# The first tile alone through merge, norms and first router heads, and eight modulation pairs between the heads of the mLSTM

## What was changed

Two new sequences, `by_tile` and `second_tile`, take the place of the merge, norms and first two router units of stream 0 in layer 0 and of the latent stream in layer 1. The first tile goes through the merge alone (`tm`, one bank for a unit); the second tile's four merge units stand between the first tile's norms; the first tile's router units 0 and 1 follow (`tr`), with the second tile's post-norm between, then the first picks. The second tile's second norm and its router units 0 and 1 stand among the first seven slots. The units of `w_out` and the first two of `w_q` are fetched once for each tile. The bias of the merge has a place of its own (`bout`). Of layer 1's twelve modulation pairs, pairs 4 to 11 leave the slots of tile 3 and stand in the mLSTM of the latent stream: two after `mk1`, two after `head1`, two after `head2`, two after `og`, and the last two sums after `head3`. The modulation is stored in DRAM in three parts and read back from there as before.

```diff
--- before.py
+++ after.py
...
@@ -113,12 +116,28 @@
             for c in range(4):
                 o += mods[1 + c] + pieces[4 + c]
             o += [("msum", 0, MODS - 1)]
-        return o + [("chanc", 0, s), ("chans", 0, s), ("chan", 0, s)] + parts("merge", 4, 0, s) + norm("post", 0, s) + norm("y", 0, s) + router(0, s)[:4]
+        o += [("chanc", 0, s), ("chans", 0, s), ("chan", 0, s)]
+        if s == 0:
+            return o + by_tile(0, 0)
+        return o + parts("merge", 4, 0, s) + norm("post", 0, s) + norm("y", 0, s) + router(0, s)[:4]
+
+    def by_tile(l, s):
+
+        a, b = 2 * s, 2 * s + 1
+        o = parts("tm", 4, l, a)
+        for x, y in zip(("posts", "postn", "ys", "yn"), parts("tm", 4, l, b)):
+            o += [(x, l, a), y]
+        return o + [("tr0", l, a), ("posts", l, b), ("tr1", l, a), ("postn", l, b)] + picks(0 if l == 0 else 4)[:2] + [("begin", l, 0)]
+
+    def second_tile(l, s):
+        b = 2 * s + 1
+        gathers(1)
+        spread([("ys", l, b), ("yn", l, b), ("tr0", l, b), ("tr1", l, b)], 6)
...
@@ -145,31 +164,36 @@
         for k, n in enumerate(gaps):
             spread(router(l, s)[4 + 4 * k:8 + 4 * k] + picks(t)[2 + 2 * k:4 + 2 * k], n)
 
-    gathers(2)
-    first_gathers(0, 0, 0, (15, 15, 15))
-    spread(mixer0(1) + picks(2)[:2], 2 * E - 47 - 12)
+    second_tile(0, 0)
...
-    spread([st for k in range(MODS) for st in [("msum", 1, k - 1)] * (k > 0) + [("mod", 1, k)]] + [("msum", 1, MODS - 1)] + norm("x", 1, 0)
+    spread([st for k in range(MODS_AHEAD) for st in [("msum", 1, k - 1)] * (k > 0) + [("mod", 1, k)]] + [("msum", 1, MODS_AHEAD - 1)] + norm("x", 1, 0)
            + parts("mk", 2, 1, 0) + parts("mv", 4, 1, 0) + [("mg", 1, 0)], 2 * E - 113 - 12)
     gathers(12)
 
-    walk += norm("x", 1, 1) + [(n, 1, 1) for n in (
-        "mg", "logf", "mq0", "gatesum", "mk0", "turnsum", "mv0", "mv1", "mv2", "sel0", "score0", "decay0", "mv3",
-        "sel1", "decay1", "score1", "sel2", "head0", "decay2", "mq1", "mk1", "score2", "sel3", "head1", "decay3",
-        "score3", "head2", "mo0", "mo1", "mo2", "mo3", "og", "head3")]
-    walk += [("heads", 1, 1)] + parts("merge", 4, 1, 1) + norm("post", 1, 1) + norm("y", 1, 1) + router(1, 1)[:4]
-    walk += picks(4)[:2] + [("begin", 1, 0)]
-    gathers(2)
-    first_gathers(1, 1, 4, (15, 32, 32))
+    def late(k):
+
+        return [st for n in (k, k + 1) for st in [("msum", 1, n - 2)] * (n - 2 >= MODS_AHEAD) + [("mod", 1, n)] * (n < MODS)]
+
+    def stages(*names):
+        return [(n, 1, 1) for n in names]
+
+    walk += norm("x", 1, 1) + stages("mg", "logf", "mq0", "gatesum", "mk0", "turnsum", "mv0", "mv1", "mv2", "sel0", "score0", "decay0", "mv3",
+                                     "sel1", "decay1", "score1", "sel2", "head0", "decay2", "mq1", "mk1") + late(4) + stages("score2", "sel3", "head1")
+    walk += late(6) + stages("decay3", "score3", "head2") + late(8) + stages("mo0", "mo1", "mo2", "mo3", "og") + late(10) + stages("head3") + late(12)
+    walk += [("heads", 1, 1)] + by_tile(1, 1)
+    second_tile(1, 1)
+    first_gathers(1, 1, 4, (11, 32, 32))
     spread(picks(5), 80)
-    gathers(2 * E - 161)
+    gathers(2 * E - 162)
     return walk
...
+    for k, behind in ((4, "head2"), (6, "head3")):
+        for n in (k + 1, k):
+            w.remove(("msum", 1, n))
+            w.insert(w.index((behind, 1, 1)) + 1, ("msum", 1, n))
...
@@ -552,10 +588,11 @@
                     for i in range(NW):
                         unit(a["w_mod"][1], i * UW)
                     sp.wait_ge(eid_ready, 16)
-                    sp.dma_start(bms[1], a["b_mod"][1].partition_broadcast(2)).then_inc(loads["bmod"], 16)
+                    sp.dma_start(mod_part(1, 0), a["b_mod"][1, 0:2 * D].partition_broadcast(2)).then_inc(loads["bmod"], 16)
                     everywhere(a["ml_b_in"][1024:3088], mlb, "mlb")
-                if l == 1 and k in (5, 9):
-                    store_mod(1, k // 4 - 1)
+                if l == 1 and k == MODS_AHEAD:
+                    sp.wait_ge(slots_free, RING + 4 * E)
+                    sp.dma_start(ring_all[0:2, 12 * D:16 * D], a["b_mod"][1, 2 * D:6 * D].partition_broadcast(2)).then_inc(loads["bmod"], 16)
                 for i in range(2 * k, 2 * k + 2):
                     if i >= NW:
                         unit(a["w_mod"][l], i * UW)
...
+            def tile_merge(st):
+                name, l, t = st
+                if name == "tm0" and t == 2:
+                    store_mod(1, 1)
+                    job_done(sp, J["msum", 1, MODS - 1])
+                    everywhere(a["ml_b_out"], bout[1], "bout")
+                    sp.wait_ge(loads["modstore"], 80)
                     mod_row(1, 1, 2, gmod[:, 0, :], "gmod")
                     sp.wait_ge(lngb_used, 4)
                     everywhere(a["ln1_g"][1], lngb[:, 0, :], "lngb")
                     everywhere(a["ln1_b"][1], lngb[:, 1, :], "lngb")
-                if l or part(st) >= 2:
+                if l or t or part(st) >= 2:
                     unit(a["ml_w_out" if l else "ab_w_out"], UW * part(st))
+
+            def tile_router(st):
+                unit(a["w_q"][st[1]], UW * part(st))
 
             def post(st):
                 _, l, t = st
                 s = t // 2
                 if t % 2:
                     return
-                unit(a["w_q"][l], 0)
-                unit(a["w_q"][l], UW)
+                if (l, s) == (0, 1):
+                    unit(a["w_q"][l], 0)
+                    unit(a["w_q"][l], UW)
                 if l == 1:
+                    store_mod(1, 2)
+                    sp.wait_ge(loads["modstore"], 96)
                     mod_row(1, 1, 5, gmod[:, 1, :], "gmod")
                 shift_scale(l, s, 3, "yn")
                 sp.dma_start(keys[:, :, :], a["keys"][l]).then_inc(loads["keys"], 16)
...
+            def tile_tokens(st):
+                if st[0] == "tm0":
+                    jobs_drained(pe, J[st] - 1)
+                by_token(J[st], next_unit(), st[2] % 2)
...
+            def tile_router(st):
+                name, l, t = st
+                i, n = t % 2, J[st]
+                for j in range(2):
+                    job_drained(pe, J["yn", l, t] + j)
...
+                wu = next_unit()
+                open_bank(n)
+                for c in range(2):
+                    for k in range(KD):
+                        mm = pe.matmul(bank(n)[:, c * P:(c + 1) * P], wu[:, k, c * P:(c + 1) * P], ht[:, k, i * P:(i + 1) * P], start=(k == 0), stop=(k == KD - 1))
+                mm.then_inc(bank_full[n % NB], 1)
+                n += 1
+                open_bank(n)
+                job_drained(pe, n - 1)
+                for c in range(2):
+                    mm = pe.matmul(bank(n)[:, c * NK:(c + 1) * NK], qh[:, c, i * P:(i + 1) * P], keys[:, 2 * part(st) + c, :], start=True, stop=True)
+                mm.then_inc(bank_full[n % NB], 1)
...
+            def tile_router(st):
+                n, i = J[st] + 1, st[2] % 2
+                job_done(dve, n)
+                top16([(tv[:, i, 2 * part(st) + c, :], ti[:, i, 2 * part(st) + c, :], bank(n)[:, c * NK:(c + 1) * NK], left[:, c * NK:(c + 1) * NK])
+                       for c in range(2)])
+                chains_end()
+                dve.sem_inc(bank_drained[n % NB], 1)
...
-                    jobs_drained(dve, J["merge3", l, s] + 1)
+                    if (l, s) == (0, 1):
+                        jobs_drained(dve, J["merge3", l, s] + 1)
+                if (l, s) != (0, 1):
+                    for i in range(4):
+                        job_drained(dve, J[f"tm{i}", l, t])
...
```

More of the change, by code:

```diff
@@ L74, in part @@
     return int(st[0][len(kind(st[0])):])
+MODS_AHEAD = 4
 def mod_pairs(l, ks):
@@ L115, in mixer0 @@
             o += [("msum", 0, MODS - 1)]
-        return o + [("chanc", 0, s), ("chans", 0, s), ("chan", 0, s)] + parts("merge", 4, 0, s) + norm("post", 0, s) + norm("y", 0, s) + router(0, s)[:4]
+        o += [("chanc", 0, s), ("chans", 0, s), ("chan", 0, s)]
[12 more added lines that the diff above has]
+        spread([("ys", l, b), ("yn", l, b), ("tr0", l, b), ("tr1", l, b)], 6)
     def picks(t):
         return [(f"pick{x}{k}", t // 4, t) for k in range(4) for x in "ab"]
-    walk = mod_pairs(0, (0, 1)) + [("norm", 0, 0)] + mod_pairs(0, (2, 3)) + [("msum", 0, 3)] + mixer0(0) + picks(0)[:2] + [("begin", 0, 0)]
+    walk = mod_pairs(0, (0, 1)) + [("norm", 0, 0)] + mod_pairs(0, (2, 3)) + [("msum", 0, 3)] + mixer0(0)
     at = 0
@@ L146, in first_gathers @@
             spread(router(l, s)[4 + 4 * k:8 + 4 * k] + picks(t)[2 + 2 * k:4 + 2 * k], n)
-    gathers(2)
-    first_gathers(0, 0, 0, (15, 15, 15))
-    spread(mixer0(1) + picks(2)[:2], 2 * E - 47 - 12)
+    second_tile(0, 0)
+    first_gathers(0, 0, 0, (11, 16, 15))
+    spread(mixer0(1) + picks(2)[:2], 2 * E - 49 - 12)
     first_gathers(0, 1, 2, (27, 32, 30))
     spread(picks(3), 36)
```

(85 more changed lines are left out.)

8 lines of the change are left out of this document (4 added, 4 removed), and 2 rows, old and new, of the table STEPS.

## What the kernel has to compute

```python
for i in range(DEPTH):                      # DEPTH = 2
    need_ctx = i < DEPTH - 1
    mod_l = (jax.nn.silu(c) @ w_mod[i] + b_mod[i])[:, None, :]
    mod_c = (jax.nn.silu(c_ctx) @ w_mod[i] + b_mod[i])[None, None, :]
    sh1l, sc1l, g1l, sh2l, sc2l, g2l = jnp.split(mod_l, N_MOD, axis=-1)
    ...
    hl = modulate(x, sh1l, sc1l)            # layer_norm(x) * (1 + scale) + shift
    hc = modulate(ctx, sh1c, sc1c)
    yc, yl = mixer(...)                     # ends in the merge: y @ w_out + b_out
    x = layer_norm(ALPHA * x + g1l * yl, ln1_g[i], ln1_b[i])
    x = layer_norm(ALPHA * x + g2l * peer(modulate(x, sh2l, sc2l), ...), ln2_g[i], ln2_b[i])
    ...                                     # the same for ctx if need_ctx

def block(xb):                              # of peer, for 128 tokens
    qh = (xb @ w_q).reshape(PEER_BLOCK, PEER_HEADS, 2, PEER_DK // 2)
    s1 = jnp.einsum('thd,hkd->thk', qh[:, :, 0], sub_k1)
    s2 = jnp.einsum('thd,hkd->thk', qh[:, :, 1], sub_k2)
    v1, i1 = lax.top_k(s1, PEER_TOPK)
    v2, i2 = lax.top_k(s2, PEER_TOPK)
    ...                                     # the 16 best sums of both: expert ids, gates
    act = jax.nn.gelu(jnp.einsum('thed,td->the', u_tab[eid], xb), approximate=False)
    return jnp.einsum('the,thed->td', g * act, v_tab[eid])
```

## Where the time went without the edit

| what | value |
|---|---|
| time, median of 3 runs | 2834.84 us (2833.0 to 2837.58) |
| the profiled execution's own time | 2830.45 us |
| its span | 2828.6 us |
| busy: PE, DVE, ACT, POOL | 79%, 60%, 34%, 33% of the span |
| moved by DMA | 957.33 MB, mean 338 GB/s |
| of it, expert gathers | 805.36 MB in 768 gathers |

### One profiled run, no edit

The page is one execution under the profiler, slowest core; times in us unless marked ns, Lnnn a source line. Parts: engine busy times, 40 slices in busy tenths (PEclk is TensorE's granted clock), DMA queues, the critical chain, the costliest instruction groups (busy, mean ns, idle before and its releaser), DMA issues.

```text
span 2828.6 us, 26414 instructions
## 1 busy us (share of the span) xinstructions
PE 2230.3 (79%) x6928; PEld 1170.0 (41%) x6928; DVE 1701.6 (60%) x4313; ACT 954.4 (34%) x2758; POOL 940.1 (33%) x772
## 2 busy tenths in 40 slices
PE   5765598799788978788877779968856888877886
PEld 3534454355333545343322235546644443322222
DVE  1545567966877467767844454444446667675555
ACT  1121133533445343333433243322202334443333
POOL 0000133343344333434443334400002345445664
PEclk7767799999899989999999999979978999989999
DMA  6444498999899999999999999942337999999997
GB/s 234 154 151 163 195 378 342 369 399 404 336 369 377 373 362 395 367 414 415 422 422 426 427 427 423 416 185 84 110 112 285 354 401 421 426 389 426 427 428 330
DMA packets 137173, 957.33 MB, mean 338 GB/s; under 512 B 17097, under 2 KB 17609, under 8 KB 23249
## 3 DMA queue, kind: packets, MB, share of 16 engines
q0 software_dynamic: 110592, 805.36, 69.5%
q1 hardware_dynamic: 26464, 150.61, 14.2%
HBM read 954.76 MB, written 1.15 MB: 338 GB/s over the span
## 4 chain that ended last, share of the span: by engine, by line
PE 27%; DMA 17%; DVE 13%; issue 5%; POOL 4%; ACT 3%; POOLq 0%; DVEq 0%; ACTq 0%; SPq 0%
DMA ring<-in_uv,rows_idx 16%; PE expert_sum L857 14%; PE bank L726 10%; POOL ring L702 4%; DVE ring L1468 3%; ACT diag L1044 1%; DVE arena L1439 1%; DVE arena L1442 1%; DVE arena L1444 1%; DVE stats L1153 1%; PE bank L734 1%; ACT wexp L1041 1%; ACT L955 0%; PE bank L879 0%; DMA rows<-mod_d 0%
## 5 line engine op out<-in xcount | busy, mean ns | idle before, releaser
L857 PE MATMUL expert_sum<-ring,diag 128*128 128x512 f32 x3072 | 1489.8, 633 | 393.6 <-ACT diag L1044 378.6
L702 POOL DMA_INDIRECT ring<-in_uv,rows_idx x768 | 939.9, 1224 | 1859.3 <-PE expert_sum L857 869.3
L1468 DVE CUSTOM_DVE_ANT_0 ring<-ring,h 128x1024 f32<-128x1024 f32 x768 | 924.2, 1224 | 545.2 <-DMA ring<-in_uv,rows_idx 534.9
L857 PEld LDWEIGHTS expert_sum<-ring,diag 128*128 128x128 f32 x3072 | 585.1, 199 | 1255.6 <-ACT diag L1044 633.4
L1039 ACT ACTIVATE gel<-dots 128x1 f32<-128x1 f32 x768 | 154.0, 201 | 1067.8 <-DVE dots L1468 1066.8
L1044 ACT ACTIVATE diag<-con,wexp 128x128 f32<-128x128 f32 x768 | 308.4, 402 | 25.1
L726 PE MATMUL bank<-ht,w 128*128 128x256 f32 x1216 | 277.8, 389 | 4.4 <-issue 1.9
L726 PEld LDWEIGHTS bank<-ht,w 128*128 128x128 f32 x1216 | 237.2, 196 | 50.7 <-issue 18.4
L1041 ACT ACTIVATE wexp<-gel,gates 128x1 f32<-128x1 f32 x768 | 226.2, 294 | 38.0
L726 PE MATMUL bank<-w,ht 128*128 128x256 f32 x960 | 212.3, 382 | 2.6 <-ACT ht L1018 1.5
L726 PEld LDWEIGHTS bank<-w,ht 128*128 128x128 f32 x960 | 183.6, 192 | 33.9 <-issue 9.3
(11 more groups left out here) (153 smaller groups left out, 1286.0 us busy)
## 6 DMA issues: line engine op xcount, KB each, us to landing
w<-in_w_mod SPq DMA_DIRECT2D x48, 1024.0 KB, 8.9
w<-in_w_q SPq DMA_DIRECT2D x24, 1024.0 KB, 6.8
w<-in_ml_w_in SPq DMA_DIRECT2D x18, 1024.0 KB, 5.0
w<-in_ab_w_in SPq DMA_DIRECT2D x14, 1024.0 KB, 6.7
ring<-in_uv,rows_idx POOLq DMA_INDIRECT x768, 11.2
w<-in_ab_w_out SPq DMA_DIRECT2D x8, 1024.0 KB, 7.7
rows<-mod_d SPq DMA_DIRECT2D x14, 512.0 KB, 6.3
w<-in_ml_w_out SPq DMA_DIRECT2D x4, 1024.0 KB, 5.0
```

Source lines behind the costliest of these rows:

```text
L702: pool.indirect_dma_start(out=ring[:, j % RING, :], out_offset=None, in_=a[f"uv{l}"][:, :], in_offset=bass.IndirectOffsetOnAxis(ap=rows_id ...
L857: mm = pe.matmul(expert_sum[:, c * 512:(c + 1) * 512], diag[:, j % NDIAG, :], ring[:, j, D + c * 512:D + (c + 1) * 512], start=(first and ...
L1468: dve.tensor_tensor_reduce(out=r, in0=r, in1=h[:, t, :], scale=1.0, scalar=0.0, op0=ALU.mult, op1=ALU.add, accum_out=dots[:, b:b + 1]).the ...
```

## Measured

New time over old: 1.002, so close to no change.

The change takes 2837.5 us (median of 12 runs, 2831.3 to 2842.16) against 2832.88 us for the kernel before in the same series; the ratio is 1.002 with a 95% interval of 1.0012 to 1.0027. The kernel is 0.2% slower, where 2803 us was forecast. Further down, each ratio is against the kernel before as it was timed again beside the run in question (medians of 2830.5 to 2832.9 us).

What follows compares the result with a forecast made beforehand. DMA was taken to bound the gather stretches, a serial TensorE and VectorE chain the stretch between the layers' gathers. From 2834.8 us, 30 us for tile order and 2 us for the pairs gave 2803 us, range 2780 to 2824.

Steps and rivals of the forecast that it cites:

- tile part: Merge, norms and first router heads done one tile first, ahead of each layer's gathers: 30 us net gain over both layers.
- move of the pairs: Eight of layer 1's modulation pairs moved from the gather slots into the mLSTM: about 2 us gain.
- head start: Serial stretch ahead of each layer's gathers: shortened by 24 us per layer, 48 us in all.
- the router heads: First router units ahead of the gathers: shrink by only 2 us, since weights are loaded into TensorE as often.
- The work taken back: Second tile's work and two more megabytes of router weights among the gathers: costs 9 us per layer.
- The pairs: Eight modulation pairs: 39 us leave a DMA-bound stretch; 53 us enter the mLSTM, counted as 37 us after hiding.
- The way to the slower side: Pairs cost 53 us plus 11 for sums, merges wait for DMA: 2845 us; slower given 0.07.

## Review

### Why the prediction was wrong

It forecast 2803 us as the sum of a tile part worth 30 us and a move of the pairs worth 2. The measured time is 2837.5 against 2832.9 us.

The main cause is that the head start of the tile order is paid back among the first slots. The second tile's second norm and its first two router heads stand there, and that stretch hides almost nothing of them. With the tile order alone the kernel took 2832.6 us, ratio 1.0004. Its first gathers came 28.3 us earlier in layer 0 and gained 15.6 us in layer 1. From gather 0 to 24 it lost 20.6 us in layer 0 and 20.4 us in layer 1, and in layer 0 some 8 us more by gather 160. With the second tile's work put ahead of the first gather the same 24 gathers took 67 to 68 us instead of 87 to 88, and the stretch from the start of the merge to the first gather got 22 us longer in either layer: the work costs 21.3 and 19.5 us in one place and 22 in the other. With one eighth of the second tile's router fetch the 24 gathers took 88.8 and 87.0 us, so bytes are not it; with one eighth of its router matmuls (6.2 us less on TensorE) they took 82.2 and 80.4 us, 6.2 and 6.6 us less.

Point by point:

- **The head start, forecast 24 us in each layer.** From the start of the merge to the first gather the change takes 24.4 us less in layer 0 (72.3 in place of 96.7), and with the tile order alone it was 21.0 us less in layer 1 (73.0 in place of 94.0). So the size of this step was nearly right; in the change itself layer 1 gained 14.7 us (79.4), for the wait told of below and a lower granted clock. One term in it was mis-sized: the router heads were expected to shrink by 2 us, since the weights are loaded as often, and the two units fell from 15.8 to 7.5 us, 1.6 us of it by the clock. That the lead at layer 0's first gather was 29.4 us is in part luck: 4.9 us were there before the merge started, in code that the change does not touch. In layer 1 the tile order alone gained only 15.6 us between the layers, since 5.4 us went ahead of the merge with the same matmuls at a lower granted clock (0.84 against 0.86), and its 21.0 us are what is left after a wait of 5.2 us for the second tile's weights.
- **The work taken back, forecast 9 us in each layer. This is the step that failed.** It was sized from the DMA time of 2 MB (5 us), some 4 us without a term of their own, and a window of 203 us in which TensorE was busy for 177 us and DMA for 0.95, as if DMA set the time there and what was left of TensorE's were room. It was not so in the first slots: with 3.7 MB of the router fetch cut nothing got faster. In layer 0 20.5 us went by gather 24 and 7.4 us more between gathers 144 and 160, in layer 1 18.7 us by gather 536: 47 us in place of 18. The timeline of the change at layer 1's first slots shows why (start us, us, engine):

```profile
2141.71 1.42 DVE L1237 BATCH_NORM_STATS2 stats<-x 128x6 f32<-128x512 f32 x2
2149.55 1.22 DVE L1308 TENSOR_TENSOR h<-h,rows 128x1024 f32<-128x1024 f32 x1
2153.25 5.25 PE L932 MATMUL expert_sum<-ring,diag 128*128 128x512 f32 x8 [5.04 <-ACT diag L1128]
2157.69 0.94 POOL L752 DMA_INDIRECT ring<-in_uv,rows_idx  x1 [7.36 <-PE expert_sum L932]
2162.10 3.73 PE L903 MATMUL bank<-ht,w 128*128 128x128 f32 x32
2166.92 3.74 PE L903 MATMUL bank<-ht,w 128*128 128x128 f32 x32
2174.59 0.94 POOL L752 DMA_INDIRECT ring<-in_uv,rows_idx  x1 [10.48 <-PE expert_sum L932]
```

  VectorE does the second tile's norm between two slots, so that TensorE stands 5.0 us; then TensorE does the router units, and no slot is freed. GpSimd waits 7.4 and 10.5 us for a free place of the ring. DMA first works off what it was asked for, and runs dry later. These are the windows of the same slots, with DMA's share as the last but one number:

```profile
2134.53:2170.50 35.97, 21.01 (x96) 13.56 (x96) 18.31 (x43) 10.30 (x27) 13.79 (x13) 0.79 0.99 407
2170.50:2178.50 8.00, 7.37 (x22) 3.60 (x21) 6.32 (x23) 3.75 (x13) 2.83 (x3) 1.00 0.81 281
2178.50:2214.50 36.00, 30.49 (x109) 19.64 (x107) 23.76 (x113) 8.38 (x22) 9.99 (x9) 0.90 0.91 332
2214.50:2222.50 8.00, 5.68 (x8) 2.42 (x9) 6.97 (x13) 3.60 (x12) 0.93 (x1) 0.58 0.39 138
```

  Each slot passes VectorE, ScalarE and TensorE in turn, so stage work on one after the other adds up. For TensorE the run with fewer router matmuls shows it; for VectorE it is read from this timeline alone.
- **The 7 us between gathers 144 and 160** were in no term. Two slots more ahead of the second stream's mixer moved its stages, the second rope stage from slot 129 to 134, behind the closing of tile 0. With the stages at their old slots the lead stayed 8.5 us and the kernel took 2828.4 us, ratio 0.9988 (0.9975 to 1.0).
- **The pairs, forecast 39 us out of the slots and 37 us into the mLSTM.** The pairs alone in their new place took 2833.8 us, ratio 1.0006: 41 us came out of the slots and 45 us went in. The mechanism was right, the pairs only change place. The size was 8 us off, and that it was not more is luck: matmuls and waits for weights were forecast at 53 us and took 40.0 (22.9 and 17.1), the sums of 8.4 us were in no term, and of the 15 us that idle time was to hide only 3 to 5 were hidden. DMA had a share of 0.56 in that stretch and TensorE waited 14.8 us for weights all the same; the three buffers hold one pair and a half. What more buffers would give was not run. A gain of 2 us became a loss of 4 us by the starts of the gathers, and of 2.4 us in the median, which is not clear of noise (95% interval of the ratio 0.9991 to 1.0022).
- **A wait that was in no term of the sum: the order of SyncE's queue.** With the pairs so late, the last part of the modulation is stored and read back between the merges of the two tiles, ahead of the second tile's weights. TensorE waited 8.2 us. With the weights asked for first, the way from layer 0's last gather to layer 1's first was 9.4 us shorter, 6 of them by shorter waits and 2.8 by a higher granted clock, and the kernel took 2829.2 us, ratio 0.999 (0.9978 to 1.0003). The Trainium skill, page "DMA: Bandwidth & Descriptors", section "Anatomy of one DMA — SWDGE (gpsimd) path", says that DMA engines do not wait on semaphores themselves, and that such a wait is made by the issuing sequencer before it dispatches. The trace agrees: the store is issued at 2062.18, the next DMA at 2066.88, and all that stands behind in that queue is issued later still.
- **The way to the slower side** was named as pairs that cost 64 us with their sums and merges by tile that wait for DMA, ending at 2845 us. The time came out on that side, and the merges did wait, 8.2 us, for the order of the queue. But the pairs cost 45 us, and the loss among the first slots, the largest of all, was not in it.

### What to carry to other kernels

Before moving work behind the start of a pipeline, ask what one step of that pipeline passes through in that very stretch, and count the moved work of each engine in full until something shows that it is hidden. Here 21.3 and 19.5 of 22 us came back within 24 slots, and the busy shares of a window of 203 us, ten times as long as the moved work, gave no sign of it. Compare the start of the same gather in both traces: where a lead is lost names the stage, in a kernel where busy shares hardly move. Take the lead from the start of the changed part, so that what the clock gave or took ahead of it stays out. After any shift of a schedule that is laid out by a program, look for stages that fell on the other side of a fixed one, and for stores and broadcasts that now stand ahead of the next weights in the same queue.

### What the runs showed of the hardware

- One fp32 matmul of the kernel shows as two records: a router unit for one tile is 16 matmuls in the code and 32 records in the trace. At a granted clock of 1.00 a record with 128x128 weights and 128 moving columns goes out every 117 ns (32 in 3.73 us), with 256 columns every 221 ns (32 in 7.07 us), in stretches without a wait. Each has its own weight load, which the profile shows as 190 to 192 ns in both cases. Thirty-two loads of 192 ns are 6.1 us, more than the 3.73 us that they took with their matmuls, so they overlap, and the duration of one does not bound the rate. I had taken it as a floor. The Trainium skill, page "TensorE: Matmul & The Clock Gate", section "LDWEIGHTS (loading the stationary operand)", gives the time of a load as columns over 1.2, in ns, from which 107 ns for 128 columns is an estimate. The trace shows 192 ns for a single load, and the measurement decides; the spacing of 117 ns is near the estimate.
- The pairs' matmuls (32 weight columns, 256 moving ones, in turn on four column groups) have loads of 110 ns and go out 32 records in 1.93 us, 60 ns each, although a single one takes 403 ns in the median. By the formula of that page of the Trainium skill an estimate for a load of 32 columns is 27 ns; the trace shows 110, and the measurement decides.
- The same 128 records took 27.9 us at a granted clock of 1.00 and 30.8 us at 0.90, 64 of them 14.05 us at 1.00 and 16.84 us at 0.83. Both pairs are the same code in two runs of this case.
- A store of two rows to DRAM kept its queue waiting for 4.7 us (2062.18 to 2066.88) before the read of the same rows could be issued.
